# A zeroed corner block, against splitting one product by its block triangle

## What was changed

The two memsets and their semaphore go. The product in step s = 1 of the scan becomes two matmuls per head: the upper 64 output rows from the 64x64 upper diagonal block and the upper 64 rows of the right side, the lower 64 output rows from all 128 rows.

```diff
-        corner_zero = sem("corner_zero")
...
             level_zero(0)
-            V.memset(xt[half[1], 0:2, :, half[0]], 0.0).then_inc(corner_zero, 1)
             rsqrt(5, 48, ratt[:].rearrange("p t c e -> p (t c e)"), ratt_ready)
...
-            V.memset(xt[half[1], 2:4, :, half[0]], 0.0).then_inc(corner_zero, 1)
             prep(2)
             prep_decay(3)
...
-                    pe.wait_ge(corner_zero, c // 2 + 1)
                     if c >= 1:
                         pe.wait_ge(r_sb, 4 * c)
                     for h in range(H):
                         rhs = rsb[:, h, :] if c >= 1 else qkv[:, 8 + h, cs]
-                        i = E.matmul(heads(5)[:, h, :], xt[:, c, h, :], rhs, start=True, stop=True)
+                        E.matmul(heads(5)[half[0], h, :], xt[half[0], c, h, half[0]], rhs[half[0], :],
+                                 start=True, stop=True)
+                        i = E.matmul(heads(5)[half[1], h, :], xt[:, c, h, half[1]], rhs, start=True, stop=True)
                     i.then_inc(v_ps, 1)
```

## The program it belongs to

```python
l_mat = a_mat + jnp.eye(C, dtype=f32)
u = lax.linalg.triangular_solve(l_mat, vc * bc[..., None], left_side=True, lower=True, unit_diagonal=True)
w = lax.linalg.triangular_solve(l_mat, k_beta * jnp.exp(gc)[..., None], left_side=True, lower=True, unit_diagonal=True)
...
def step(state, inp):
    q_i, k_i, u_i, w_i, g_i, a_i = inp
    v_new = u_i - jnp.einsum("bhcd,bhde->bhce", w_i, state)
    ...
```

## The kernel as it stood

| what | before |
|---|---|
| median of 3 runs (lowest to highest) | 1103.15 us (1097.19 to 1104.39) |
| profiled execution, its time and its span | 1103.15 us, 1101.4 us |
| mean granted TensorE clock | 0.978 of full |
| TensorE matmul busy | 1066.9 us, 97% |
| VectorE busy | 554.7 us, 50% |
| ScalarE busy | 370.0 us, 34% |
| GpSimd busy | 388.2 us, 35% |

### Its profile

One profiled execution on the slowest core, in us unless ns is written; L12 is line 12 of the kernel. 1 busy time (PEld: TensorE's weight loads), 2 busy tenths in 40 slices (PEclk: granted clock), 3 DMA queues, 4 the chain that ended last, 5 costly groups with the idle time before them and its releaser, 6 DMA issues.

```text
span 1101.4 us, 14682 instructions
## 1 busy us (share of the span) xinstructions
PE 1066.9 (97%) x5840; PEld 879.2 (80%) x5840; DVE 554.7 (50%) x844; ACT 370.0 (34%) x520; POOL 388.2 (35%) x109
## 2 busy tenths in 40 slices
PE   9999999999999999999987788999999999999998
PEld 7988888888888788789775567888888888888886
DVE  5864434445344679923335763383544343454444
ACT  7522222232222434243354554152222222222210
POOL 0354444343435314332421101063534353534340
PEclk9999999999999999999996988999999999999999
DMA  8342232323232312322010000131332323232311
GB/s 298 118 151 88 103 114 76 114 76 114 76 114 76 115 39 77 115 77 77 31 49 1 2 1 1 39 115 61 131 109 82 114 76 114 78 113 76 114 38 76
DMA packets 15735, 94.71 MB, mean 86 GB/s; under 512 B 2128, under 2 KB 2128, under 8 KB 5456
## 3 DMA queue, kind: packets, MB, share of 16 engines
q1 hardware_dynamic: 15696, 94.17, 24.0%
HBM read 92.06 MB, written 2.10 MB: 85 GB/s over the span
## 4 chain that ended last, share of the span: by engine, by line
PE 92%; DVE 3%; ACT 3%; issue 1%; DMA 1%; SPq 0%; POOL 0%; DVEq 0%; ACTq 0%
PE bank L1194 83%; ACT prob L621 1%; PE bank L1517 1%; PE bank L1427 1%; DMA x<-x_in 1%; PE bank L1214 1%; PE bank L1520 1%; PE bank L1462 1%; DVE xn L1031 1%; PE bank L1707 0%; ACT prob L624 0%; PE bank L1685 0%; PE bank L1581 0%; DVE rowmax L1047 0%; DVE prob L1045 0%
## 5 line engine op out<-in xcount | busy, mean ns | idle before, releaser
L379 POOL TENSOR_TENSOR wlo<-raw,whi 128x2048 fp32r<-128x2048 f32 x80 | 370.1, 4628 | 617.5 <-ACT whi L438 604.2
L1194 PE MATMUL bank<-ahi,whi 128*128 128x512 f32 x944 | 370.6, 393 | 0.5 <-DVE alo L740 0.5
L1194 PE MATMUL bank<-ahi,wlo 128*128 128x512 f32 x944 | 368.6, 391 | 0.0
L1194 PE MATMUL bank<-alo,whi 128*128 128x512 f32 x944 | 368.6, 390 | 0.0
L438 ACT ACTIVATE whi<-raw 128x2048 fp32r<-128x2048 f32 x80 | 152.7, 1911 | 348.8 <-PE bank L1194 326.3
L1194 PEld LDWEIGHTS bank<-ahi,whi 128*128 128x128 f32 x944 | 178.1, 189 | 38.4 <-ACT ahi L460 0.9
L1194 PEld LDWEIGHTS bank<-ahi,wlo 128*128 128x128 f32 x944 | 178.0, 189 | 37.3
L1194 PEld LDWEIGHTS bank<-alo,whi 128*128 128x128 f32 x944 | 178.1, 189 | 36.5
L861 DVE SCALAR_TENSOR_TENSOR x<-bank,x 128x512 f32<-128x512 f32 x176 | 121.4, 690 | 89.9 <-PE bank L1194 89.2
L1194 PE MATMUL bank<-hhi,whi 128*128 128x512 f32 x352 | 137.2, 390 | 1.8 <-DVE x L861 1.7
L1194 PE MATMUL bank<-hlo,whi 128*128 128x512 f32 x352 | 137.0, 389 | 0.0
(11 more groups left out here) (251 smaller groups left out, 859.2 us busy)
## 6 DMA issues: line engine op xcount, KB each, us to landing
raw<-stream SPq DMA_DIRECT2D x80, 1024.0 KB, 4.8
raw<-stream SPq DMA_DIRECT2D x6, 512.0 KB, 5.8
x<-x_in SPq DMA_DIRECT2D x4, 512.0 KB, 7.6
out<-x SPq DMA_DIRECT2D x8, 256.0 KB, 2.0
raw<-stream SPq DMA_DIRECT2D x4, 256.0 KB, 6.9
memx<-mem_in SPq DMA_DIRECT2D x2, 512.0 KB, 10.5
cst<-const_in SPq DMA_DIRECT2D x1, 480.0 KB, 5.8
cst<-const_in SPq DMA_DIRECT2D x1, 256.0 KB, 5.6
```

The costliest lines, as they stand in the source:

```text
L379: nc.gpsimd.tensor_tensor(wlo[:, u % RING, :], raw[:, u % RAW, :], whi[:, u % RING, :].bitcast(F32), ALU.subtract).then_inc(w_lo, 1)
L1194: ins = E.matmul(dst, a, b, start=(n == 0 and i == 0), stop=(n == last and i == 2))
```

## Expected

The mixer's chain of waits between TensorE, VectorE and ScalarE was taken as the bound; 0 and 0.48 us off for the memsets, nothing added for overlapping pairs, sum -0.5 us: 1102.6 us, 8 times in 10 between 1098.0 and 1106.5.

## On the chip

Run time went up by 0.72%.

The changed kernel takes 1111.42 us (median of 20 runs, 1104.53 to 1118.23), the kernel before 1104.80 us (20 runs, 1097.19 to 1107.19). The ratio of the runs is 1.0072 with a 95% interval of 1.0047 to 1.0097: slower by 0.7%, some 8 us (the ratio goes by the means of the runs, 1111.8 and 1103.8 us; the medians lie 6.6 us apart). The profiled execution of the changed kernel took 1115.32 us with a span of 1113.5 us and a mean granted clock of 0.972, that of before 1103.15 us with a span of 1101.4 us and 0.978.

The account below looks back on a forecast made before the run.

Parts of the forecast that it names:

- the attention products: Mixer, TensorE: 64-column tiles start in pairs 0.01 us apart, run 0.27 us side by side; new pairs alike would cost nothing extra.
- The way to the other side: Split products on the chain: pairs don't overlap, time doubles, 5.2 us more less 0.5, ending at 1107.9 us, slower by 0.4%.
- the first memset: Beside the first inverse, where the chain runs through TensorE's projection and VectorE has time to spare: counted as nothing.
- the second: Memset on the chain between the inverse's last update and the preparation of chunk 2: its removal saves 0.48 us.
- the projection that the prediction named: TensorE's projection beside the first inverse, 5.47 us at 531.63, claimed to carry the chain while the first memset runs.

## Review

### Why the prediction was wrong

The prediction was no measurable change, 1102.6 us; measured were 1111.42 us against 1104.80 us before, slower by 0.7%.

**The main cause.** The two matmuls of a head, one on a 64x64 tile and one on a 128x64 tile, don't overlap, and TensorE waits at every change from one to the other. The product of four heads takes 2.88 us at the full granted clock (2.4 GHz) where the single 128x128 matmuls took 0.99 us, and 4.9 us in place of 1.9 us at the low clock (1.2 GHz). There are four such products, all on the chain of waits that sets the end. With the split alone and the memsets put back, the product is again 2.88 us and the kernel takes 1116.81 us, like the changed kernel at the same granted clock. With as many matmuls but both tiles 128x64, the product takes 0.97 us and the kernel 1102.03 us, 0.9980 of before.

**The step that failed** is the one that took the attention products as a model: two tiles of 64 columns start there 0.01 us apart and run side by side, "if the new pairs do the same, a product costs about what it cost before". The rows that it went by show two tiles of 128 rows each. The new pair has one tile of 64 rows and one of 128. Two 128x64 tiles in place of the pair do run side by side (they start within 0.01 us, the four heads take 0.97 us); the 64x64 and the 128x64 tile don't (a matmul starts every 0.36 us, the four heads take 2.88 us). The rows that carried the sum said nothing on a mixed pair; a like pair was read as if it were the same. The Trainium skill, TensorEngine Tiling (Array Packing), section Key Properties, has the distinction: "Changing tiling mode (not just tile) drains the TensorE". The trace agrees: each load of a tile of the other shape stands idle for 0.17 us first, and in a run of like tiles it doesn't.

**The way to the other side** had the right mechanism and too small a size. It let the pair not overlap, counted twice the time of each product, 5.2 us on the chain less 0.5, and ended at 1107.9 us. Twice the time is what the split costs with the 64x64 matmuls grouped ahead of the 128x64 ones: 2.03 us, one change of shape in the middle. In the changed order there are six changes more, 0.14 us each, and they bring it to 2.9 times. At the full clock the chain then grows by about 1.9 us for chunks 0, 2 and 3 and by 1.1 us for chunk 1, whose product had waited for ScalarE before; less 0.5 for the memset that is 3 x 1.9 + 1.1 - 0.5 = 6.3 us, an estimate from these rows. With chunks 0 and 2 at the low clock, as in both profiled executions, the four grew by 9.0 us, and less the memset the estimate is 8.5 us. Among the runs with a granted clock of 0.984 or more the changed kernel took 7.2 us longer than before (1104.9 against 1097.7 us), with runs of one kernel spread over up to 5 us. So the split explains the loss. How much the clock adds is open: where a product falls into a stretch of low clock it loses some 3 us and not 1.9, and 9 of 21 runs of the changed kernel had a clock of 0.966 to 0.972, below every one of 25 runs of before whose clock is on record; whether the split brings the lower clock with it isn't shown.

**What held.** The prediction counted nothing for the first memset and 0.5 us for the second, which lay on the chain. The first ran at 530.6 us, while the chain ran through small matmuls of the inverse (not yet through the projection that the prediction named), so it was not on the chain. With GpSimd writing the zeros in place of VectorE and the single product kept, the preparation of chunk 2 began 0.75 us sooner after the inverse (0.5 us had been counted), and the kernel took 1102.38 us, 0.9994 of before with an interval of 0.9971 to 1.0017: a gain of that size is too small to be seen in the time. By the traces the removed memset, 0.5 to 0.75 us, is about a tenth of what the split cost.

### What to carry to other kernels

A matmul that skips zero rows streams as many columns as one that multiplies by them (with the 64x64 matmuls grouped ahead of the 128x64 ones, four of the first took 1.08 us and four of the second 1.09 us), so this block triangle had nothing to gain on TensorE by being split. Read a pair's overlap from rows with the same two tile shapes, rows and columns both, and look at the idle time ahead of the weight loads. Making both tiles 128x64, zeros included, cost nothing here (0.97 us). Where two shapes can't be avoided, group them: here that brought a product from 2.88 to 2.03 us. And a time that follows the granted clock from run to run by several us is to be compared among runs of like clock before it is given to a change.

### What was not expected of the hardware

A change of tile shape costs 0.14 us at the full clock between fp32 matmuls of 128 streamed columns, where a 128x128 matmul takes 0.22 us of the chain when it follows another. And two tiles whose outputs lie in different halves of the partitions don't overlap when they differ in rows, although the same two halves overlap when both tiles have 128 rows.
